# First expert gate products interleaved with the gathers that feed them, in a one-core diffusion layer

## The diff under test

Each pair of gathers becomes a call, `first_gathers(q)`. Of the first group's gate products (pair 0, part 0), step q comes after the gathers 2q+2 and 2q+3 and waits for the copies of the gathers 2q and 2q+1 alone. TensorE's read of the number of rounds moves behind the second group, and VectorE's `count_rounds` behind the eighth copy.

```diff
-            for v in range(8):
-                if v % 2 == 0:
-                    pe.wait_ge(tok_split, v + 2)
-                gather(0, v if v >= 2 else None, v)
-            pe.wait_ge(acc_done, START + 8)
-            pe.wait_ge(route_ready, 1)
-            nr = pe.value_load(rounds_i[0:1, 0:1], min_val=1, max_val=MAX_ROUNDS)
+            def first_gathers(q):
+
+                for v in (2 * q, 2 * q + 1):
+                    if v % 2 == 0:
+                        pe.wait_ge(tok_split, v + 2)
+                    gather(0, v if v >= 2 else None, v)
 
             def group(it, now, first=False):
-                pe.wait_ge(acc_done, START + it * 24)
+                if first:
+                    first_gathers(0)
+                else:
+                    pe.wait_ge(acc_done, START + it * 24)
...
                         for q in range(4):
+                            if first and p == 0 and part == 0:
+                                if q < 3:
+                                    first_gathers(q + 1)
+                                pe.wait_ge(acc_done, START + 2 * q + 2)
                             w = [expert_chunk(c0 + 8 * part + 2 * q + e) for e in range(2)]
...
             group(0, 0, first=True)
             group(1, 1)
+            pe.wait_ge(route_ready, 1)
+            nr = pe.value_load(rounds_i[0:1, 0:1], min_val=1, max_val=MAX_ROUNDS)
...
                 gathered(v_, 0, v_)
-                if v_ == 4:
-                    count_rounds()
+            count_rounds()
```

## What the kernel has to compute

```python
def moe_ffn(h, router_w, router_b, w_gate, w_up, w_down):
    scores = jax.nn.softmax((h @ router_w).astype(F32) + router_b.astype(F32), axis=-1)
    ...  # best group of 4 experts, then its top 2: combine (T, 16)
    y = jnp.zeros_like(h)
    for e in range(N_EXPERTS):
        act = jax.nn.silu(h @ w_gate[e]) * (h @ w_up[e])
        y = y + combine[:, e:e + 1].astype(h.dtype) * (act @ w_down[e])
    return y
```

## Baseline

| | |
|---|---|
| median of 3 runs | 1434.47 us |
| the profiled execution: its time / its span | 1436.8 us / 1435.0 us |
| PE busy | 1352.1 us (94%) |
| DVE busy | 739.5 us (52%) |
| ACT busy | 419.6 us (29%) |
| DMA over the span | 434.08 MB, mean 303 GB/s |

### Profiler output for the unedited kernel

How to read it: one execution, slowest core, us unless ns; L and a number is a source line. 1 busy time by engine, 2 the same in 40 slices (tenths; PEclk the granted TensorE clock), 3 DMA queues, 4 the chain that set the end, 5 groups by cost and what they waited for, 6 DMA issues and landing times.

```text
span 1435.0 us, 18705 instructions
## 1 busy us (share of the span) xinstructions
PE 1352.1 (94%) x7408; PEld 920.2 (64%) x7408; DVE 739.5 (52%) x1215; ACT 419.6 (29%) x448; POOL 0.2 (0%) x4
## 2 busy tenths in 40 slices
PE   5798999999999999999999999979999999998896
PEld 1255777788887777888888899953443443443443
DVE  4554348865666647667676776461341331322224
ACT  2343248744433233424434333211001000000004
POOL 0000000000000000000000000000000000000000
PEclk9799999999999999999999999979999999999999
DMA  9988656655554368777867785609999999999994
GB/s 366 416 313 348 261 224 238 236 219 220 206 211 174 118 248 361 285 278 263 312 249 285 266 346 183 234 26 423 419 422 419 420 422 421 421 420 422 421 421 166
DMA packets 59561, 434.08 MB, mean 303 GB/s; under 512 B 6624, under 2 KB 6688, under 8 KB 7456
## 3 DMA queue, kind: packets, MB, share of 16 engines
q1 hardware_dynamic: 58176, 421.55, 74.6%
q10 hardware_dynamic: 1312, 11.50, 2.0%
HBM read 430.93 MB, written 2.10 MB: 302 GB/s over the span
## 4 chain that ended last, share of the span: by engine, by line
PE 78%; DMA 8%; DVE 8%; ACT 4%; issue 2%; ACTq 0%; SPq 0%; DVEq 0%
PE ps L439 76%; DMA ring<-w_exp 5%; DMA norm_x<-ctx_t 2%; DMA ring<-w_ada 1%; DVE ring_r L1403 1%; ACT arena_r L1217 1%; ACT arena L1140 1%; DVE kvx L1915 1%; PE ps L689 0%; PE ps L462 0%; DVE arena L1505 0%; DVE spec L1869 0%; DVE arena L1502 0%; DVE spec L1699 0%; DVE kvx L1696 0%
## 5 line engine op out<-in xcount | busy, mean ns | idle before, releaser
L439 PE MATMUL ps<-norm_x_r,ring_r 128*128 128x256 f32 x640 | 185.8, 290 | 1.0 <-ACT proj L1197 1.0
L1657 DVE TENSOR_TENSOR ring_r<-ring,arena_r 128x2048 fp32r<-128x2048 f32 x52 | 118.9, 2289 | 99.7 <-ACT arena_r L1217 85.9
L439 PE MATMUL ps<-arena_r,proj_r 128*128 128x256 f32 (+1 forms) x720 | 153.5, 316 | 5.2 <-DVE kvx L1915 5.2
L439 PE MATMUL ps<-ring_r,norm_x_r 128*128 128x512 f32 x384 | 152.0, 396 | 1.0 <-DVE proj L1555 1.0
L439 PEld LDWEIGHTS ps<-arena_r,proj_r 128*128 128x128 f32 x720 | 113.5, 192 | 33.3 <-issue 19.5
L439 PE MATMUL ps<-arena_r,norm_x_r 128*128 128x512 f32 x432 | 133.2, 389 | 0.0
L439 PEld LDWEIGHTS ps<-norm_x_r,ring_r 128*128 128x128 f32 x640 | 123.3, 193 | 4.1 <-issue 2.0
L1217 ACT ACTIVATE arena_r<-ring 128x2048 fp32r<-128x2048 f32 x42 | 80.3, 1915 | 128.9 <-PE ps L439 120.2
L439 PE MATMUL ps<-ring,norm_x 128*64 128x512 f32 x352 | 100.8, 597 | 5.7 <-DMA ring<-w_exp 4.5
L439 PEld LDWEIGHTS ps<-arena_r,norm_x_r 128*128 128x128 f32 x432 | 81.1, 188 | 16.8
L439 PE MATMUL ps<-ring,spec 128*64 128x512 f32 x328 | 89.9, 596 | 1.6 <-DMA norm_x<-w_exp 1.2
(11 more groups left out here) (317 smaller groups left out, 2379.5 us busy)
## 6 DMA issues: line engine op xcount, KB each, us to landing
ring<-w_exp SPq DMA_DIRECT2D x125, 1024.0 KB, 17.6
ring<-w_in SPq DMA_DIRECT2D x80, 1024.0 KB, 5.0
ring<-w_ada SPq DMA_DIRECT2D x72, 1024.0 KB, 9.6
norm_x<-w_exp SPq DMA_DIRECT2D x34, 1024.0 KB, 16.4
ring<-w_br SPq DMA_DIRECT2D x16, 1024.0 KB, 4.9
ring<-w_out SPq DMA_DIRECT2D x16, 1024.0 KB, 4.9
con<-w_exp SPq DMA_DIRECT2D x16, 1024.0 KB, 17.6
lru_m<-w_exp SPq DMA_DIRECT2D x16, 1024.0 KB, 18.3
```

The lines of the kernel that those rows point to most:

```text
L439: return pe.matmul(o, l, r, start=start, stop=stop, **kw)
L1657: dve.tensor_tensor(ring_r[:, slot], ring[:, slot], w_hi[HIGH_OF[slot]], ALU.subtract).then_inc(split_lo, 1)
```

## Timing with the edit

The edit hardly moved the run time (-0.28%).

The kernel with the change takes 1429.37 us (median of 16 runs, 1424.57 to 1433.34) against 1433.59 us before (16 runs, 1430.43 to 1437.35): a ratio of 0.9972, 95% interval 0.9961 to 0.9982, or 4.2 us less. 9.3 us had been forecast.

The account below looks back on a forecast made before the run. The weight stream was taken to bound the mixture: starting 10 us earlier and pausing twice for about 0.4 us, it keeps 9.3 us, so 1434.5 - 9.3 = 1425.2 us, with a range of 1421.5 to 1430.5 us.

Parts of the forecast that it names:

- the stream bounds the mixture: In the mixture, the weight stream sets the end; TensorE waits for it only now and then, 5.9 us in seven waits.
- the first gate step ends 10 us earlier: At the mixture's start, step 0 ends at 954.9 instead of 964.8 us, so the stream starts 10 us earlier.
- a clock not yet full: The first gate step before the change takes 5.15 us, the second 3.44, because the clock is not yet full.
- The rival: First pair's eight gate and up steps: clock falls to half, costing 27.5 us, end about 1451 us; chance of slower 0.03.
- the stream would pause only twice: Over the first four gate steps, the stream pauses twice for about 0.4 us, so 9.3 us of its lead remain.
- TensorE would gain 6.1 us less 1.1: On the first gate steps TensorE gains 6.1 us and pays about 1.1 us for the read behind the second group.
- give up the 5.9 us of its waits on the ring: In the mixture, TensorE can give up 5.9 us of waits for weights; with 5.0 gained, 10.9 us to follow the stream.
- the interleaving was the source: At the first gate steps, step 0 needs only the copies of gathers 0 and 1; the stream thus starts 10 us earlier.

## Looking back

### Why the prediction was wrong in size

The main cause of the measured 4.2 us: the weight stream sets the end of the mixture, but after the change it runs into its own buffers. It starts 10.0 us earlier and then loses about 4.8 us in four pauses in which no slot is free, so it ends up about as far ahead as TensorE is, 5.5 us, and the time from the first gather to the end of the span falls by 5.3 us (489.8 to 484.5). The same account, the stream's earlier start less its pauses, fits the other kernels: with the stream's start held back, 4.2 us and no pause, and the end came 4.5 us earlier than before; with only the register read and the count of rounds moved, 3.5 us and no pause, and 3.8 us.

- That the stream bounds the mixture, and not TensorE: right, and shown. With 6.9 us of TensorE's first up products left out, the kernel before gained only 0.6 us from the first gather on; most of the rest became waits for weights (11.1 us on the ring instead of 5.9). The Trainium skill, on its page "Perfetto Trace Analysis" (section "Optimization Strategy"), says to look at the gaps of the engine that limits a stretch and ask which semaphore ends them; here TensorE's waits on the loads before, and the stream's on TensorE's counts after, are these gaps.
- That the first gate step ends 10 us earlier: right. The first load was issued 10.0 us earlier, counted from the first gather. The first product no longer stands behind eight gathers, a register read and a gap of 2.19 us. The slow first step of the kernel before was put down to a clock not yet full; the granted clock had been full (1.00 from 957.4 to 959.6 us) and fell behind that gap. The rival, by which the alternating work halves the clock over the first pair's steps, did not come: the granted clock was 1.00 from 955 to 985 us.
- That the stream would pause only twice, for 0.4 us each, and keep 9.3 us: this is the step that failed. The first two pauses measured 0.7 and 0.8 us, as the first three steps released their chunks 5.7 us apart and not 5.3 and 5.4. Two more, 1.0 us near 989 and 2.4 us from 1010 to 1016 us, were not in the sum at all. The sum had followed the stream through the first four steps only and then taken slots for granted. Three of the first 16 chunks lie in buffers used once, so their release lets no load start; and nothing is released between a pair's last up step and its first down step (5.7 us here) nor between its last down step and the next pair's first gate step (7.6 us). The stream before had been late enough never to run out of loads there. With the same change and the stream's start held back by 5.8 us, the kernel lost only 0.8 us and the pauses vanished: this part of the early start was hardly worth anything. With half of the first up products left out, the last two pauses vanished, and the change was worth 8.5 us from the first gather on instead of 5.3 (5.8 instead of 4.2 by the medians).
- That TensorE would gain 6.1 us less 1.1 for the moved register read: nearly right. It gained 5.5 us by its second pair, and behind the second group, where the read now stands, there is a gap of 0.42 us. That it would also give up the 5.9 us of its waits on the ring, and so follow a stream 9.3 us earlier: wrong, these waits stayed at 6.0 us. The prediction weighed TensorE's 5 us as something that need only follow the stream; they were the term that set the result, since the stream can run no further ahead than its slots.
- That the interleaving was the source: only in part. With the register read and the count of rounds moved and the gathers left ahead of the products, the time from the first gather fell by 3.8 us already in the trace; by the medians it was 1.5 us, with an interval that reaches no change. The read and the count had stood in the way of the first product, and the gap of 2.19 us was followed by a slow first step (5.15 us instead of 3.5).

What stays open: how much of the measured 4.2 us belongs to the moves and how much to the interleaving. The single traces say 3.8 and 1.5 us, the medians 1.5 and so about 2.7, and the executions differ by several us ahead of the first gather, the reason for which was not tried. The read and the count were not moved one without the other.

### What to carry to other kernels

A stream that starts earlier gains only as much as its buffers let it keep: follow the releases until the stream's lead is either spent or safe, count buffers that are never reloaded out of them, and look for stretches where the consumer releases nothing. If the consumer itself gains less than the stream's head start, expect about the consumer's gain, as here (5.5 of 10.0 us, and 5.3 us at the end), unless slots were to spare. And when a change is smaller than the spread ahead of it, measure from a fixed event in the trace to the end, not from the start.

### What the runs showed of the hardware

After TensorE's gap of 2.19 us the next gate step ran at a granted clock of 0.67 in the mean, part of it at 1.2 GHz; after a gap of 1.09 us it ran at 1.00, the full 2.4 GHz. The windows of these first steps, in the kernel before and in the one where only the register read and the count of rounds were moved:

```profile
959.60:964.80 5.20, 5.19 (x18) 1.95 (x20) 2.78 (x16) 0.00 (x0) 0.00 (x0) 0.67 0.01 3
```

```profile
958.80:962.30 3.50, 3.49 (x18) 1.22 (x19) 1.83 (x12) 0.00 (x0) 0.00 (x0) 1.00 0.02 5
```

So the gap of 2.19 us cost another 1.7 us behind it, in slow products. It was so in all three traces with the read ahead of the first product: in the kernel before with part of the later scatters left out, and with half of the first up products left out, the gap was 2.15 us, and the step behind it ran at 0.68 and 0.67. The Trainium skill's page "TensorE: Matmul & The Clock Gate" (section "What's actually happening") describes a gate that halves the clock when TensorE has been idle. The halved level in these traces agrees with that; that a gap of about 2.2 us was followed by it, and one of 1.09 us was not, is what these runs measured.
